# A hybrid layer on one core: the first projection slab moved in among the conditioning slabs, five of its tiles summed in four passes, and the tokens loaded first

### Which function is being tuned?

```python
mod = jax.nn.silu(c) @ ada_w + ada_b                 # 1024 -> 6 * 1024
sh1, sc1, g1, sh2, sc2, g2 = jnp.split(mod, 6, axis=-1)
h = x * rsqrt(mean(x * x) + 1e-6) * norm1_g * (1 + sc1) + sh1      # modulate
mq, mk, mv, mo, mi, mf, sz, sxbc, sdt, nq, nk, nv = project(h, w_in)   # 1024 -> 3228
```

### Which lines change?

- **Order of slabs.** The list becomes a0, a1, gz, a2, a3, a4, none, a5, a6, a7, none, zd, q, k, none, none, o, v, and so on (a for conditioning). "None" leaves the slot as it is, so gz stays in slot 2 and the other six conditioning slabs turn round in slots 0, 1 and 3. `load_slab` waits for the last slab that really lay in the slot. The numbers of all later slabs rise by four, and keep their slots.
- **Four passes.** `z_pass(j, tiles)` waits for both halves of the scaling of channel blocks 2j and 2j + 1 and adds their two products to the partial sums of the tiles, in five PSUM banks (0 and 4 to 7). Passes 0 to 2 stand between products and picks: tiles 0 and 1, product 2j + 2, tiles 2 and 3, pick 2j + 2, product 2j + 3, tile 4, pick 2j + 3. Pass 3 finishes the five tiles. The groups then go on with tile 5 of gz.
- **Product before pick.** Before, product m + 1 stood before pick m; now each pick follows its own product, with transposes or partial products between. Product 0 follows the transposes of tile 5.
- **Tokens first, tile by tile.** The 14 small loads move from SP's queue to ScalarE's, ahead of its other work, and SP starts with the tokens. The 1/sqrt is made for each tile by itself, in two instructions on GpSimd, between its clears. ScalarE's and VectorE's orders become: two tiles' squares and norms, then the conditioning vectors' columns and Silu, then in a loop square (norm) of tile i and copy of tile i - 2. A Silu of one element stands ahead of the first square.
- **ScalarE** scales its block before it copies the next two rows (before: after).

```diff
-    return [ada[m] for m in MODS1] + win1 + win2 + [None, None] + ada[8:] + wout
+    a = [ada[m] for m in MODS1]
+    return (a[:2] + win1[:1] + a[2:5] + [None] + a[5:] + [None] + win1[1:4] + [None, None]
+            + win1[4:] + win2 + [None, None] + ada[8:] + wout)
...
-    G1, WOUT = 24, 40
+    G1, WOUT = 28, 44
+    A_S = [0, 1, 3, 4, 5, 7, 8, 9]
...
-        RS_M, RS_S, RS_N2, RS_F = 3, 4, NT + 4, 2 * NT + 4
+        RS_M, RS_S, RS_N2, RS_F = NT, NT + 1, 2 * NT + 1, 3 * NT + 1
...
+        Z_BANK = (0, 4, 5, 6, 7)
+        NZ = len(Z_BANK)
 
         def pj_bank(q):
+            if q < NZ:
+                return bk[Z_BANK[q]]
             if q < pe_index[n_early]:
-                return bk[4 + q % 4]
+                return bk[4 + (q - NZ) % 4]
             return bk[3 + (q - pe_index[n_early]) % 3]
 
         def pj_bank_before(q):
 
-            for first, banks in ((pe_index[n_early], 3), (0, 4)):
-                if q >= first:
-                    return q - banks if q - banks >= first else None
+            if q < NZ or pe_index[n_early] <= q < pe_index[n_early] + 3:
+                return None
...
-            for dst, src, rows in ((V_C, c_ctx, 8), (V_C + 8, c, 8), (V_ADAB, ada_b, 48), (V_N1, norm1_g, 8),
-                                   (V_N2, norm2_g, 8), (V_MG, m_norm_g, 2), (V_SG, s_norm_g, 3), (V_CB, conv_b, 5),
-                                   (V_CW, conv_w, 15)):
-                sp.dma_start(vecs[dst:dst + rows, :], src.rearrange("(a b) -> a b", b=P)).then_inc(vecs_in, 16)
-            for dst, src, n in ((R_FB, f_bias, 8), (R_DTB, dt_bias, 12), (R_ALOG, a_log, 12), (R_D, d_skip, 6),
-                                (R_M0, state_m, 8)):
-                sp.dma_start(smalls[:, dst:dst + n], src.rearrange("(a b) -> a b", a=1)).then_inc(vecs_in, 16)
-
             def load_slab(s):
+                if slabs[s] is None:
+                    return
                 mat, a, n = slabs[s]
-                if s >= RING:
-                    sp.wait_ge(*last_read[s - RING])
+                read = [t for t in range(s % RING, s, RING) if t in last_read]
+                if read:
...
-            for s in range(8 + RING):
+            for s in range(14):
...
+            pool.memset(ones[:], 1.0)
+            pool.memset(half[:], -0.5)
+            link(pool.memset(ident[:], 0.0))
+            pool.affine_select(out=ident[:], in_=ident[:], compare_op=ALU.not_equal, fill=1.0, base=0,
+                               pattern=[[-1, P]], channel_multiplier=1).then_inc(consts_ready, 1)
...
+            def x_rstd(i):
+
+                pool.wait_ge(sumsq_done, i + 1)
+                one = rstd[:, 0, i:i + 1]
+                pool.tensor_scalar(one, sumsq[:, 0, i:i + 1], 1.0 / D, EPS, ALU.mult, ALU.add).then_inc(msq_done, 1)
+                pool.wait_ge(msq_done, i + 1)
+                pool.tensor_tensor(one, one, half[:, 0:1], ALU.pow).then_inc(rstd_done, 1)
+
             pool.memset(gt[:], 0.0)
+            x_rstd(0)
             pool.memset(Cst[:], 0.0)
+            x_rstd(1)
             pool.memset(Hst[:], 0.0)
-            pool.memset(ones[:], 1.0)
-            pool.memset(small[:], 0.0).then_inc(consts_ready, 1)
+            pool.memset(small[:], 0.0)
+            for i in range(2, NT):
+                x_rstd(i)
...
-            act.wait_ge(vcol_done, 1)
-            nc.scalar.activation(scol[:], vcol[:, V_C:V_C + 16], ACT.Silu).then_inc(scol_done, 1)
+            for dst, src, rows in ((V_C, c_ctx, 8), (V_C + 8, c, 8), (V_ADAB, ada_b, 48), (V_N1, norm1_g, 8),
+                                   (V_N2, norm2_g, 8), (V_MG, m_norm_g, 2), (V_SG, s_norm_g, 3), (V_CB, conv_b, 5),
+                                   (V_CW, conv_w, 15)):
+                act.dma_start(vecs[dst:dst + rows, :], src.rearrange("(a b) -> a b", b=P)).then_inc(vecs_in, 16)
+            for dst, src, n in ((R_FB, f_bias, 8), (R_DTB, dt_bias, 12), (R_ALOG, a_log, 12), (R_D, d_skip, 6),
+                                (R_M0, state_m, 8)):
+                act.dma_start(smalls[:, dst:dst + n], src.rearrange("(a b) -> a b", a=1)).then_inc(vecs_in, 16)
+
+            act.wait_ge(consts_ready, 1)
+            nc.scalar.activation(mrow[:, 0, 0:1], half[:, 0:1], ACT.Silu)
+
             def x_square(i):
                 act.wait_ge(rows_in[i], 16)
                 if i >= 2:
...
-            for i in range(6):
+            x_square(0)
+            x_square(1)
+            act.wait_ge(vcol_done, 1)
+            nc.scalar.activation(scol[:], vcol[:, V_C:V_C + 16], ACT.Silu).then_inc(scol_done, 1)
+            for i in range(2, NT):
                 x_square(i)
-            for i in range(2):
-                x_turned(i)
-            for i in range(6, NT):
-                x_square(i)
-            x_turned(2)
+                x_turned(i - 2)
             mod_row(0)
-            for i in range(3, 6):
-                x_turned(i)
+            x_turned(NT - 2)
+            x_turned(NT - 1)
             mod_row(1)
-            for i in range(6, NT):
-                x_turned(i)
             act.wait_ge(xt_act, NT)
             act.wait_ge(xt_dve, NT)
             for j in range(4):
+                act.wait_ge(gs_done, j + 1)
+                k = 2 * j + 1
+                for t, tok in ((0, slice(0, P)), (1, slice(P, T))):
+                    ins = nc.scalar.activation(hT[:, k, tok], hT[:, k, tok], ACT.Identity,
+                                               scale=gs[0][:, k, t:t + 1], bias=modcol[:, k, t:t + 1])
+                ins.then_inc(xt_act, 1)
                 for q in range(2 * j + 2, min(2 * j + 4, 8)):
                     mod_row(q)
-                act.wait_ge(gs_done, j + 1)
-                k = 2 * j + 1
-                for s, tok in ((0, slice(0, P)), (1, slice(P, T))):
-                    ins = nc.scalar.activation(hT[:, k, tok], hT[:, k, tok], ACT.Identity,
-                                               scale=gs[0][:, k, s:s + 1], bias=modcol[:, k, s:s + 1])
-                ins.then_inc(xt_act, 1)
 
 
...
-            def mods(ms, slab0, between=lambda m: None):
-
-
-                prev = None
-                for m in list(ms) + [None]:
-                    between(m)
-                    if m is not None:
-                        s = slab0 + m - ms[0]
-                        slab_ready(s)
-                        if m >= 2:
-                            pe.wait_ge(mrow_full, m - 1)
-                        for k in range(KD):
-                            q = k % 4
-                            ins = mm(bk[1 + m % 2][32 * q:32 * q + 32, 0:SLAB], scol32[:, k, :], ring[:, s % RING, k, :],
-                                     start=(k < 4), stop=(k >= 4), tile_position=(0, 32 * q))
-                        ins.then_inc(mod_full, 1)
-                    if prev is not None:
-                        pe.wait_ge(mrow_full, prev + 1)
-                        if prev >= 1:
-                            pe.wait_ge(modT_done, prev)
-                        for b in range(2):
-                            ins = mm(bk[3][:, 2 * b:2 * b + 2], mrow[:, prev % 2, b * P:b * P + P], pick[:],
-                                     start=True, stop=True)
-                        ins.then_inc(modT_full, 1)
-                    prev = m
+            def product(m):
+
+                slab_ready(A_S[m])
+                if m >= 2:
+                    pe.wait_ge(mrow_full, m - 1)
+                for k in range(KD):
+                    q = k % 4
+                    ins = mm(bk[1 + m % 2][32 * q:32 * q + 32, 0:SLAB], scol32[:, k, :], ring[:, A_S[m] % RING, k, :],
+                             start=(k < 4), stop=(k >= 4), tile_position=(0, 32 * q))
+                ins.then_inc(mod_full, 1)
+
+            def pick_row(m):
+
+                pe.wait_ge(mrow_full, m + 1)
+                if m >= 1:
+                    pe.wait_ge(modT_done, m)
+                for b in range(2):
+                    ins = mm(bk[3][:, 2 * b:2 * b + 2], mrow[:, m % 2, b * P:b * P + P], pick[:], start=True, stop=True)
+                ins.then_inc(modT_full, 1)
 
             pe.wait_ge(consts_ready, 1)
             pe.wait_ge(vecs_in, 16 * 14)
@@ -1353,12 +1366,37 @@
                                               X[:, i, k * P:k * P + P], ident[:])
                 ins.then_inc(xt_full, 1)
 
-            def x_turns(m):
-                if m is not None and m < 3:
-                    for i in range(3 * m, 3 * m + 3):
-                        x_turn(i)
-
-            mods(range(8), 0, x_turns)
+            def z_pass(j, tiles):
+
+                pe.wait_ge(xt_dve, NT + j + 1)
+                pe.wait_ge(xt_act, NT + j + 1)
+                for i in tiles:
+                    for k in (2 * j, 2 * j + 1):
+                        ins = mm(pj_bank(i)[:, 0:256], hT[:, k, i * P:i * P + P], ring[:, 2, k, 0:256],
+                                 start=(k == 0), stop=(k == KD - 1))
+                    if j == 3:
+                        ins.then_inc(pj_full, 1)
+
```

(68 more changed lines are left out.)

40 lines of the change are left out of this document (17 added, 23 removed).

### What does the profiler show before the change?

How to read it: one execution, slowest core, us unless ns; L and a number is a source line. 1 busy time by engine, 2 the same in 40 slices (tenths; PEclk the granted TensorE clock), 3 DMA queues, 4 the chain that set the end, 5 groups by cost and what they waited for, 6 DMA issues and landing times. The chain is left out here.

```text
span 1695.6 us, 28611 instructions
## 1 busy us (share of the span) xinstructions
PE 1627.8 (96%) x11310; PEld 1416.4 (84%) x11310; DVE 702.0 (41%) x1778; ACT 395.1 (23%) x954; POOL 356.7 (21%) x427
## 2 busy tenths in 40 slices
PE   5999999999999899999989999999999999999997
PEld 3876876666678666788889999999999999999994
DVE  3001047785556887122353332233333223333225
...
GB/s 317 140 46 53 58 39 57 61 96 35 56 29 94 215 173 226 89 112 75 117 266 362 301 288 269 271 300 264 308 294 290 269 278 291 270 308 288 291 211 113
DMA packets 213442, 323.03 MB, mean 191 GB/s; under 512 B 29680, under 2 KB 102377, under 8 KB 213371
## 3 DMA queue, kind: packets, MB, share of 16 engines
...
...
## 5 line engine op out<-in xcount | busy, mean ns | idle before, releaser
L1805 PE MATMUL psum<-arena 128*128 128x144 f32 x4096 | 505.9, 286 | 9.6 <-issue 7.4
L1805 PEld LDWEIGHTS psum<-arena 128*128 128x128 f32 x4096 | 502.6, 190 | 12.6 <-issue 12.6
L1815 PE MATMUL psum<-arena 128*128 128x144 f32 x2048 | 253.5, 286 | 0.0
L1815 PEld LDWEIGHTS psum<-arena 128*128 128x128 f32 x2048 | 251.8, 190 | 0.0
L1403 PE MATMUL psum<-arena 128*128 128x384 f32 x720 | 242.5, 492 | 0.0
L2457 DVE TENSOR_TENSOR arena<-gt,psum 128x144 f32<-128x144 f32 x128 | 38.9, 304 | 452.4 <-PE psum L1805 452.4
L852 POOL DMA_INDIRECT expert_list<-gt x128 | 125.9, 984 | 468.3 <-DVE gt L2443 424.2
L1403 PEld LDWEIGHTS psum<-arena 128*128 128x128 f32 x720 | 134.3, 191 | 89.8 <-issue 2.5
L1406 PE MATMUL psum<-arena 128*128 128x256 f32 (+2 forms) x864 | 165.3, 352 | 0.0
L1406 PEld LDWEIGHTS psum<-arena 128*128 128x128 f32 x864 | 145.6, 192 | 18.0 <-issue 1.7
L2327 DVE SCALAR_TENSOR_TENSOR arena<-arena,gt 128x1024 f32<-128x1024 f32 x128 | 158.9, 1279 | 1.4 <-DMA arena<-affinity_rows 1.4
...
## 6 DMA issues: line engine op xcount, KB each, us to landing
...
arena<-in_x_sample SPq DMA_DIRECT2D x16, 512.0 KB, 4.6
arena<-affinity_rows SPq DMA_DIRECT2D x16, 512.0 KB
...
out<-arena SPq DMA_DIRECT2D x9, 512.0 KB
```

What stands on the lines that cost most here:

```text
L1805: ins = mm(bank[:, 0:SLOTS], w[:, k, col], xeT[:, k, :], start=(k == 0), stop=(k == KD - 1))
L1815: ins = mm(bk[4 + db % 2][:, 0:SLOTS], wslot[4 + db // 4][:, k, (db % 4) * P:(db % 4) * P + P], hid[:, k, :], start=(k == 0), stop=(k == K ...
```

### How fast was the old version?

| | us |
|---|---|
| median of 3 runs | 1699.26 (1696.63 to 1700.47) |
| profiled execution, its own time | 1697.35 |
| its span in the trace | 1695.6 |
| TensorE busy | 1627.8 (96% of the span) |
| VectorE busy | 702.0 (41%) |
| ScalarE busy | 395.1 (23%) |
| GpSimd busy | 356.7 (21%) |

### What happened to the run time?

The edit hardly moved the run time (+0.36%).

The changed kernel is slower: a median of 1705.68 us (1703.13 to 1706.15, five runs) against 1698.16 for the kernel before on the same chip (1696.63 to 1700.47, five runs). The ratio is 1.0036, with an interval of 1.0025 to 1.0047. The profiled execution took 1703.13 (span 1701.1), the shortest of the five (its mean granted clock is 0.989, that of the other four 0.986 to 0.987), so what the trace shows is the small end of the loss: +5.8 on the profiled execution of before, where the medians differ by 7.5 and the ratio stands for 6.1.

A forecast was written before the change was run, and what follows sets the result against it. TensorE, busy 96% of the span, was taken as the bound. Front and passes gave -0.6 us, one low-clock stretch +1.7: +1.1, so 1698.4 profiled and 1700.4 as the median, range 1694.8 to 1706.0.

The forecast's parts named there:

- rival 1: TensorE's clock falls at every join of the passes: +6.2 us, 1705.5, slower; chance 0.20.
- The front's start: ScalarE's first square, behind 14 load issues, the table load and a dummy Silu: taken at 7.2 us.
- rival 3: The small loads land late, sharing the DMA engines with the tokens: between 1 and 6 us, 1704 in the middle; chance 0.05.
- the period of 1.7 per tile: Loop over token tiles in the front: 1.7 us per tile, 2.0 where transposes run at the lower clock.
- the waits of 2.2 at three joins: TensorE stands still 2.2 us in each of three rounds, behind the second pick, until ScalarE has scaled the block pair.
- rival 4: TensorE waits for a slab inside the passes; one late slab is +2.7 us, 1703; chance 0.02.
- the marker: Start of ScalarE's evacuation of projection tile 4: 66.54 us before, forecast 65.95 at full clock, near 67.6 with a low stretch.
- The front: Work up to the end of the first block pair's scaling: forecast 32.9 us against 37.4 before, 4.5 earlier.
- The rounds: Passes 0 to 2 with their products, picks and wait for the scaling: 9.5 us each, three times.
- The last pass: Pass 3, five tiles' pairs of products: 4.3 us, plus 0.2 to the evacuation of tile 4.
- The clock: TensorE at half speed around the joins: one short low stretch at the entry to the passes, +1.7 us.
- Rival 2: The front is faster than its sum, by table load, period, clock and Cst clear: -3.7 us, 1695.6, faster; chance 0.19.

The follow-up runs named there:

- e5: e4 with the 14 small loads back on SP behind the first two token tiles, and rstd 1 ahead of the clear of Cst: 1689.14 us, ratio 0.9949.
- e10: The changed kernel with GpSimd's clears of Cst, Hst and small moved behind the last rstd: 1705.48 us, ratio 1.0034 to the kernel before.
- e6: The kernel before with only its 14 small loads issued by ScalarE instead of SP: 1700.78 us, ratio 1.0011.
- e1: The changed kernel run once more without an edit: 1705.84 us, ratio 1.0043 to the kernel before.
- e7: The changed kernel with four extra matmuls, results unread, in each of the four joins: 1703.16 us, ratio 1.0026 to the kernel before.
- e4: The changed kernel with both products of each round put ahead of its partial products on TensorE: 1693.23 us, ratio 0.9970 to the kernel before.

### Where the prediction was right and where it was wrong, step by step

**The range held, in part by luck.** The forecast of no difference was off by 5.3 us, and the kernel is slower by 0.36%, more than the 0.2% that was named as the bound of no change; "slower" had a chance of 0.24. The range reached to 1706.0 because it took in most of rival 1, whose mechanism is not what happened. Its upper end was not built from the terms that made the loss: the slowed norm, the longer rounds and the late load.

**Right.** The front's start (first square 7.31, forecast 7.2), the loads in time (TensorE turned vecs at 10.66; landed by 10.7 was needed, so rival 3 falls, though by little), the period of 1.7 per tile, the waits of 2.2 at three joins (2.20, 2.20, 2.20) and 2.38 at the entry, no wait for a slab (rival 4 falls), and one low stretch at the entry in the profiled execution. The slow first transposes were there too (24 in 5.38 from 14.31, 1.8 a tile against 1.06 later). That they ran at the lower clock, as the prediction has it, no row shows: the windows give 1.00 for that stretch, and the clock's first record is at 20.42.

**Wrong by 2.6 at the marker, 70.26 against 67.65 (65.95 and the 1.7 of a low stretch).** It is made of three terms.
- The front, 1.6: 34.51 for 32.9. The failed step is the one that took each norm at 0.69 to 0.75 from the earlier trace rows and charged the clear of Cst only as GpSimd's own time (0.9 before rstd 1). Clears also slow VectorE's norm beside them: 1.43 and 1.90 here, 2.74 in e5, 0.75 and 0.75 with the clears elsewhere (e10). Norm 1 starts at 11.53 where 11.05 was summed, and takes 1.90 where 0.75 was; norm 0's 1.43 delays VectorE by nothing, since it then waits 0.71 for rstd 1. By the Trainium skill GpSimd shares its SBUF interfaces with VectorE, and contention comes with instructions of VectorE in a 2-port mode or with two inputs in SBUF (GPSIMD Engine Reference, Specifications). The norm has one such input, so it would have to be in the 2-port mode, which no trace shows. That there is contention the traces do show, and its price: 0.7 to 2.0 us for a norm.
- The rounds, 0.7: each is 9.83 at full clock where 9.5 was summed, 0.33 three times over, because the five tiles' partial products take 4.7 of TensorE inside a round where 4.3 was taken; and the low stretch cost the first one 1.4 (3.36 against 1.96 for its products), 0.3 less than was taken for it.
- The last pass, 0.3: 4.85 from its scaling (65.41) to the evacuation, where 4.55 was taken.

**Missing: 1.7 us behind the marker.** The prediction took it that what is lost in the first 50 us "reaches the end unchanged". Near 425 us the second load of decay rows landed about 5 us later, and the score chain waited 1.6. Fourteen loads moved at the start of the queue had been priced at 14 issues and nothing else. The prediction drew on a page for this term. By the Trainium skill starting DMAs on several engines saves only the sequencer's time (DMA: Bandwidth & Descriptors, Issuing engines are not separate DMA queues). By that rule all of the cost would lie in the issues, but e6 shows some of it in a load 400 us later.

**The clock** was a term with the right mechanism and a size that doesn't hold still: one stretch in the profiled execution, two in the second one (e1). Filled joins (e7) make the median 2.5 us better, which is about 1.5 stretches at 1.7, though the intervals overlap. Rival 1, with its clock low at every join and 1705.5, gave nearly the measured time, but by a mechanism the traces refute: no profiled execution shows more than two. Rival 2 falls with the front.

**What the sum should have asked.** It found the three waits of 2.2 at their right size and let them stand, as the price of a front that was 4.5 earlier. With the entry's they are 8.98 us, the largest item of the change, and e4 shows that they belong to the order on TensorE and not to the passes: only 0.89 of them are left there. From the first to the last scaling after takes 30.9 (34.51 to 65.41) and e4 20.4 (34.67 to 55.04). Of the 10.5 between them 2.6 each are from the second and third round, 4.0 from the first, whose products now go ahead of its scaling's end, and 1.4 the low stretch.
